# Weight casts of a two-layer decoder: which tiles are cast straight into the ring, and when the others are cast

### What does this kernel compute?

```python
z = x @ w_in                       # (B, L, 2576), columns split among the mixers
y_a = a_b * causal_dwconv(a_c * a_h)              # short gated conv
o, new_s = gla(q, k, v, log_a, s0)                # gated linear attention
y_c = silu(LN(causal_dwconv31(c_a * sigmoid(c_g)) + b))
y_d = u * (tril(W_s) @ LN(v) + b)                 # u, v = split(gelu(z_d))
y = concat(y_a, y_b, y_c, y_d) @ w_out
x = layer_norm(ALPHA * x + y, ln1_g, ln1_b)
h = jnp.square(jax.nn.relu(x @ w_ff1)) @ w_ff2    # d_ff = 4096
x = layer_norm(ALPHA * x + h, ln2_g, ln2_b)
```

### What was edited?

- DIRECT gets the first two tiles of w_out in layer 0 and all sixteen feed-forward tiles of layer 1: they are cast into the ring at their first use (block 4), and the image is stored from there.
- The ahead casts ("wx") of layer 1 are then seven (five of w_in, two of w_out) in place of 23; they are issued at three stages of blocks 1, 2 and 3 in place of eight.
- The remaining six early casts ("wy") stand 19 us later in the list, and two constants of the mixer's fourth part are loaded at a stage of their own ("dl").
- The mixer of block 7 is cut before its stage sg: the first part is woven into block 5 as before, the rest into block 6.
- In the last block the last down-projection works row chunk by row chunk (both column halves of a chunk, then the next chunk).

```diff
@@ -75,7 +75,7 @@
 
 
 FIRST_CASTS = [0, 1] + ff_tiles(0)
-DIRECT = [("f", 0, j) for j in FIRST_CASTS[8:]]
+DIRECT = [("f", 0, j) for j in FIRST_CASTS[:2] + FIRST_CASTS[8:]] + [("f", NSB, j) for j in ff_tiles(NSB)]
 PLACE = {t: ("fr", i) for i, t in enumerate(FRING)}
 PLACE.update({t: ("mr", i) for i, t in enumerate(MRING)})
 DEPTH_OF = {"fr": 3, "mr": 2}
@@ -160,7 +160,7 @@
 
     if stage[0] in ("pause", "cpad"):
         return 4.0 if stage[0] == "pause" else 3.0
-    if stage[0] in ("sd", "sg"):
+    if stage[0] in ("sd", "sg", "cout"):
         return 2.0
     if stage[0] == "turn":
         return 3.5
@@ -181,7 +181,7 @@
         for c in range(n):
             out += ([("pause", k)] if c == 0 else []) + [("turn", k, c)] + ([("xr", k, c + 2)] if c + 2 < n else [])
     if k % NSB == 0:
-        out += [("mcon", k), ("dw", k)] if k else []
+        out += [("mcon", k), ("dw", k), ("dl", k)] if k else []
     if s:
         i = out.index(("turn", k, 4))
         out[i:] = [("v", k, 0), ("v", k, 1)] + out[i:] + [("lr", k), ("v", k, 2), ("gate", k)]
@@ -224,6 +224,8 @@
 
 
 def dn_stages(k, q):
+    if k == NBLK - 1 and q == 3:
+        return [("dn", k, q, ch, c) for c in range(nchunks(k)) for ch in range(2)]
     return [("dn", k, q, ch, c) for ch in range(2) for c in range(nchunks(k))]
 
 
@@ -277,6 +279,10 @@
     return u[0] + u[1] + u[2] + d[0] + u[3] + u[4] + d[1] + u[5] + u[6] + d[2], u[7], d[3]
 
 
+
+SPLIT = ("sg", NBLK - 1, 0)
+
+
 def all_stages():
 
 
@@ -287,6 +293,7 @@
     out = m0[:i] + spread(m0[i:], turns, 1, 0.4) + op_stages(0)
     m1 = [x for x in m1 if x not in turns]
     out += spread(m1[:9], [("tr", 0, c) for c in range(nchunks(0))], 6, 1) + weave(fs[:20], m1[9:])
+    rest = []
     for k in range(NBLK):
         if k:
             fs, ups, dn = ff_parts(k)
@@ -299,8 +306,11 @@
             ops = op_stages(k + 1)
             n = len(ops) // 2
             ms = ms[:i] + ops[:n] + ms[i:j] + ops[n:] + ms[j:]
+            if k + 3 == NBLK:
+                i = ms.index(SPLIT)
+                ms, rest = ms[:i], ms[i:]
         elif k + 1 < NBLK:
-            ms = [("pause", k), ("pause", k)] + op_stages(k + 1)
+            ms = rest + [("pause", k)] + op_stages(k + 1)
         out += weave(fs, ms) + ups
         n = nchunks(k + 1) if k + 1 < NBLK else 0
         out += spread(dn, [("tr", k + 1, c) for c in range(n)], len(dn) - n - 1, 1)
@@ -317,6 +327,7 @@
     for c in range(4):
         later(0.0, "al", 0, c)
     later(0.0, "mcon", 0)
+    later(0.0, "dl", 0)
     for i, t in enumerate([("m", 0, 0), ("m", 0, 1)] + FRING[:3]):
         later(0.0, "ws", 0, t)
         for c in range(4, NACC):
@@ -324,8 +335,8 @@
                 later(0.0, "al", *CHUNKS[c])
     later(40.0, "ln", 0, 0)
     later(90.0, "ln", 0, 1)
-    for j in FIRST_CASTS[:8]:
-        later(0.0, "wy", 0, j)
+    for j in FIRST_CASTS[2:8]:
+        later(19.0, "wy", 0, j)
     for s in stages:
         while todo and min(todo)[0] <= now:
             x = min(todo)
@@ -399,16 +410,16 @@
         for t in last.get(s, ()):
             if tile_after(t):
                 todo.append((now if tile_after(t) in DIRECT else max(now, use[tile_after(t)] - 16.0), tile_after(t)))
-        out += [("ws", 0, t) for t in first.get(s, ()) if t in DIRECT]
+        out += [("ws", t[1], t) for t in first.get(s, ()) if t in DIRECT]
         if s[0] == "dn" and 0 < s[1] < NSB and s[2:] in CASTS_AT:
-            i = (s[1] - 1) * 8 + CASTS_AT.index(s[2:])
-            if i < 23:
+            i = (s[1] - 1) * 3 + CASTS_AT.index(s[2:])
+            if i < 7:
                 out.append(("wx", s[1], i))
     return out
 
 
 
-CASTS_AT = [(0, 0, 3), (0, 1, 1), (0, 1, 3), (1, 0, 1), (1, 0, 3), (1, 1, 1), (1, 1, 3), (2, 0, 1)]
+CASTS_AT = [(0, 1, 1), (1, 0, 3), (2, 0, 1)]
 CHUNKS = [(k, c) for k in range(NBLK) for c in range(nchunks(k))]
 STAGES = with_transfers(with_followers(all_stages()))
 
@@ -1597,7 +1608,7 @@
                         pool.wait_ge(*got(*last_use(tile_before(tile))))
                         if cast_in(tile_before(tile)):
                             pool.wait_ge(*at(name + "s", tile_before(tile)))
-                    pool.e.dma_start(out=wbuf(tile).ap(0, [[n, 8], [1, n]]), in_=wsrc(0, tile)).then_inc(*up16("c" + name, tile))
+                    pool.e.dma_start(out=wbuf(tile).ap(0, [[n, 8], [1, n]]), in_=wsrc(layer(k), tile)).then_inc(*up16("c" + name, tile))
                 elif stage == "xr":
                     c, = a
                     i = ROW_SEQ["turn", k, c]
@@ -1617,7 +1628,7 @@
                     i, = a
                     tile = ("m", 4, i) if i < 5 else ("f", 4, i - 5)
                     n = wcols(tile)
-                    pool.wait_ge(*got("dn", k, *CASTS_AT[i % 8]))
+                    pool.wait_ge(*got("dn", k, *CASTS_AT[i % 3]))
                     pool.e.dma_start(out=DAP(wc_d, (23 + i) * 128 * WCOLS, [[WCOLS, 128], [n, 8], [1, n]]), in_=wsrc(1, tile)).then_inc(*up16("wx%d" % i, 1))
                 elif stage == "dw":
                     l = layer(k)
@@ -1662,7 +1673,7 @@
                     if k:
                         sp.wait_ge(*got("gate", k - 1, 0))
                     sp.e.dma_start(out=gw2.c(0, 128, parts=16), in_=DAP(gw2_d, l * 16 * 128, [[128, 16], [1, 128]])).then_inc(*up16("gw2", l))
-                elif stage == "dw":
+                elif stage == "dl":
                     if l:
                         sp.wait_ge(*at("yd", k - 1, len(pairs(k - 1)) - 1))
                     sp.e.dma_start(out=dlng.c(0, 512), in_=DAP(dln_d, l * 512, [[0, 128], [1, 512]])).then_inc(*up16("dconst", l, 0))
@@ -1675,8 +1686,8 @@
                     sp.wait_ge(*got(*last_use(before)))
                     if cast_in(before):
                         sp.wait_ge(*at(slot_of(before)[0] + "s", before))
-                    t0 = (tile[0], 0, tile[2])
-                    if l or not cast_in(t0):
+                    t0 = (tile[0], NSB * l, tile[2])
+                    if not cast_in(t0):
                         sp.wait_ge(*at("wx%d" % (image_of(tile) % 23), l))
                     else:
                         sp.wait_ge(*at(slot_of(t0)[0] + "s", t0))
```

### What did one profiled run look like?

One profiled execution on the slowest core, in us unless ns is written; L12 is line 12 of the kernel. 1 busy time (PEld: TensorE's weight loads), 2 busy tenths in 40 slices (PEclk: granted clock), 3 DMA queues, 4 the chain that ended last, 5 costly groups with the idle time before them and its releaser, 6 DMA issues.

```text
span 1831.7 us, 28187 instructions; the slowest of 8 cores (1821.0 to 1831.7 us)
## 1 busy us (share of the span) xinstructions
PE 1647.7 (90%) x9238; PEld 812.9 (44%) x9238; DVE 854.8 (47%) x1796; ACT 711.2 (39%) x1314; POOL 155.3 (8%) x172
## 2 busy tenths in 40 slices
PE   4677999998977898999999998999898889999995
PEld 2333444444443444444445453454444344444452
DVE  3534536542563255654455353553455525365325
ACT  3234344352521453425353362435353145236233
POOL 2101011110110010110101010000100000000001
PEclk9988999999998999999999998999999889999998
DMA  9999678787889369998999357424732315534332
GB/s 190 203 161 200 193 142 179 175 193 205 175 148 162 71 185 215 235 154 191 234 211 146 102 161 239 166 88 144 232 120 81 121 50 184 209 123 177 116 115 81
DMA packets 103564, 296.51 MB, mean 162 GB/s; under 512 B 16960, under 2 KB 67040, under 8 KB 79328
## 3 DMA queue, kind: packets, MB, share of 16 engines
q1 hardware_dynamic: 49056, 238.72, 39.9%
q0 software_dynamic: 53664, 55.64, 26.3%
q10 hardware_dynamic: 704, 0.35, 0.1%
HBM read 314.97 MB, written 68.62 MB: 209 GB/s over the span
## 4 chain that ended last, share of the span: by engine, by line
PE 67%; DMA 10%; DVE 10%; issue 7%; ACT 5%; POOL 0%; DVEq 0%; another core or an unknown queue 0%; ACTq 0%; SPq 0%; POOLq 0%
PE pst L790 41%; PE pst L1040 22%; DVE s_acc L1287 3%; DMA s_mr<-wc 3%; DMA s_fr<-w_in 2%; DMA s_fr<-wc 2%; DMA x<-s_acc 2%; DMA yp<-s_acc 1%; ACT s_sring L1247 1%; DMA ngs<-scr 1%; PE pst L1021 1%; ACT L1209 1%; ACT s_ymix L1216 1%; DVE s_acc L1290 1%; DVE s_hbuf L1575 0%
## 5 line engine op out<-in xcount | busy, mean ns | idle before, releaser
L1040 PE MATMUL pst<-s_fr,s_hbuf 128*128 128x512 bf16 x2176 | 509.2, 385 | 13.3 <-DMA s_fr<-wc 9.9
L790 PE MATMUL pst<-s_xbF,s_fr 128*128 128x512 bf16 (+1 forms) x2560 | 511.9, 353 | 6.0 <-ACT s_sring L1247 5.1
L790 PEld LDWEIGHTS pst<-s_xbF,s_fr 128*128 128x128 bf16 x2560 | 230.4, 99 | 246.1 <-issue 22.3
L1247 ACT ACTIVATE s_sring<-pst 128x512 f32<-128x512 f32 x320 | 168.6, 531 | 432.1 <-PE pst L790 357.4
L1040 PEld LDWEIGHTS pst<-s_fr,s_hbuf 128*128 128x128 bf16 x2176 | 211.6, 99 | 261.2 <-issue 35.4
L790 PE MATMUL pst<-s_xbM,s_mr 128*128 128x512 bf16 (+3 forms) x1280 | 256.2, 350 | 21.5 <-DMA s_mr<-wc 7.8
L1582 DVE SCALAR_TENSOR_TENSOR s_acc<-s_acc,pst 128x512 f32<-128x512 f32 x204 | 139.5, 686 | 195.7 <-PE pst L1040 195.7
L790 PEld LDWEIGHTS pst<-s_xbM,s_mr 128*128 128x128 bf16 (+1 forms) x1280 | 114.3, 98 | 148.3 <-issue 35.6
L1575 DVE TENSOR_TENSOR s_hbuf<-s_sring 128x512 bf16<-128x512 f32 x120 | 73.4, 611 | 195.5 <-ACT s_sring L1247 195.5
L790 PE MATMUL pst<-s_mr,s_ymix 128*128 128x512 bf16 x544 | 128.1, 384 | 5.9 <-ACT s_ymix L1216 5.9
L1642 POOL TENSOR_TENSOR s_fst<-s_fst,s_cNH 128x1 f32<-128x1 f32 x68 | 59.7, 877 | 748.2 <-DVE s_fst L1280 748.2
(11 more groups left out here) (164 smaller groups left out, 1228.5 us busy)
## 6 DMA issues: line engine op xcount, KB each, us to landing
s_fr<-wc SPq DMA_DIRECT2D x118, 1024.0 KB, 8.2
s_mr<-wc SPq DMA_DIRECT2D x44, 1024.0 KB, 10.8
wc<-w_ff POOLq DMA_DIRECT2D x22, 1024.0 KB, 41.6
wc<-s_fr SPq DMA_DIRECT2D x13, 1024.0 KB, 12.0
s_fr<-w_ff POOLq DMA_DIRECT2D x10, 1024.0 KB, 13.9
x<-s_acc SPq DMA_DIRECT2D x17, 512.0 KB, 4.5
s_acc<-x SPq DMA_DIRECT2D x17, 512.0 KB, 7.9
s_acc<-xp SPq DMA_DIRECT2D x16, 512.0 KB, 12.3
```

The lines of the kernel that those rows point to most:

```text
L790: ins = pe.e.matmul(out, lhsT, rhs, start=start and i == 0, stop=stop and i == len(pieces) - 1, **kw)
L1040: ins = pe.e.matmul(b.c(0, 512), hidden(k, q, hc, c * 128, 128), w.c(hc * 512, 512), start=hc == 0, stop=hc == 7)
L1247: act.e.activation(r.c(0, tn), bank("up", k, q, hc, t).c(0, tn), AF.Relu).then_inc(*free("up", k, q, hc, t))
```

### How fast was the old version?

| | kernel before |
|---|---|
| time, median of 3 | 1823.55 us |
| profiled execution, time | 1833.31 us |
| profiled execution, span of the slowest core | 1831.7 us |
| TensorE matmuls busy | 1647.7 us, 90% |
| VectorE busy | 854.8 us, 47% |
| ScalarE busy | 711.2 us, 39% |
| GpSimd busy | 155.3 us, 8% |
| queue of SP (loads, stores) | 238.72 MB, 39.9% of 16 DMA engines' span |
| queue of GpSimd (casts, rows) | 55.64 MB, 26.3% |
| chain that ended last | PE 67%, DMA 10%, DVE 10%, issue 7%, ACT 5% |

### Faster or slower?

Slower: a run takes 0.98% more time than it did.

The changed kernel takes 1843.14 us (median of 4 runs, 1842.88 to 1847.19), the kernel before 1825.6 us beside it: ratio 1.0098, 95% interval [1.0072, 1.0124]. It is slower by about 1%. Some executions take longer, at a lower granted clock of one die's cores: medians here are of all runs, ratios and intervals leave such executions out. The profiled execution of before was one of its longer ones (time 1833.31 us), so the medians lie further apart, 17.5 us. The cores of this execution of the changed kernel differ by up to 27 us; where it matters, the text says what the other cores show.

A forecast was written before the change was run, and what follows sets the result against it. The prediction took TensorE's busy time plus its waits to set the end. It added 57 us of losses to 1823.5 us and took off 32 us of gains: 1848 us, range 1812 to 1880, slower at 0.69.

The forecast's parts named there:

- The image for dv has no lead left: Block 4's dv stages: image cast in block 2 just before use, so TensorE sits out cast and load, about 32 us.
- The second w_out tile: Block 4's second projection tile, cast in block 3 with some 12 us of stages ahead of use: about 20 us more.
- SP, while it waits for an image, holds up the ring, 5 us: SP queue: waiting for an image delays the ring's other loads, some 5 us lost.
- The sixteen casts into the ring cost nothing: Second layer, block 4: casts land in 13.9 us as in block 0, two tiles of work hide them, no cost.
- Mixer of block 7 cut in two, 10 us: Rest of block 7's mixer woven into block 6 fills idle at and about 1400 to 1500 us: 10 us gained.
- Row-wise last stages, 7 us: End of kernel: row-wise last dn stages take 7 of the 20 us without matmuls.
- The start, 10 us: Direct first projection tiles and later casts give back perhaps 10 of the 16 us idle at 100 to 150 us.
- Other DMA waits, 5 us: DMA waits other than those named, no place given: 5 us gained.
- The strongest case for the other side, 1811 us: Lone casts land in about 14 us, two stalls cost 35 us, start gives 25, gains 47: 1811 us.

### Why was the prediction right, and why its terms were not?

The changed kernel is slower by about 1% (1843.1 against 1825.6 us, ratio 1.0098 [1.0072, 1.0124]); 1848 us was predicted, in a range of 1812 to 1880. The main cause is two waits of TensorE for DMA: 16.0 us for the weight tile of the dv stages (the fifth of w_in, in block 4's mixer), whose image was cast to DRAM too late, and 21.5 us at the layer boundary, where the second layer's casts into the ring fall on its rows' stores and loads and a row stands queued behind a cast. Together with a third wait of 2.7 us and with what followed from them they cost 43.3 us in the profiled executions; 33.6 us came back elsewhere, about 15 of them because fewer casts run ahead. With the seven images cast earlier alone the kernel took 0.9958 of the time before, with the first four tiles of block 4 alone cast ahead again 1.0007, and with the second layer's casts into the ring undone, which sets the old cast stages back too and so removes both waits, 0.9865 (1811.1 us).

- **The image for dv has no lead left: right, its size half.** The prediction read from the order of stages that the cast of this image would be issued right ahead of its use. It was issued at 755.8 us, TensorE's last work before dv was a matmul at 755.1, and dv ran at 771.4. The wait was put at 32 us, from an estimate of 22 us for a lone cast and the median 10.8 us of a load; cast and load took 9.6 and 5.8 us. The median of 41.6 us that stood behind the estimate holds six casts of the start (160.9 us in the median); the 23 casts of blocks 1 to 3 took 13.7 to 56.9 us before, with up to four within 20 us and a DMA share of 0.98 from 700 to 800 us, where it is 0.48 in the changed kernel. The wait of 16.0 us cost 18.3 us, since the matmuls behind it took another 2.3 us more than usual. Casting the images earlier removed it on all cores and brought the depthwise conv of block 4, which follows dv, 15.3 us forward.
- **The second w_out tile: right in kind, far too large.** 20 us were expected; it waited 2.7 us, because cast and load took 9.4 and 6.2 us against 13 us of stages ahead. From the depthwise conv to the last down-projection ahead of the boundary the changed kernel lost 4.7 us in all.
- **SP, while it waits for an image, holds up the ring, 5 us: hardly there.** Behind the late images no core of the changed kernel waited for a tile of the other ring for more than 0.2 us.
- **The sixteen casts into the ring cost nothing: wrong, the step that failed.** The prediction put them at nothing because the same casts land in 13.9 us in block 0. But block 4 begins where the second layer's rows are stored and loaded again. The DMA engines are full there from 1100 to 1150 us (share 1.05, before 0.54 in the last 30 us), a cast that lands in 14.0 us in the median took 41.3 us, and the row behind it in the same queue 44.1 us. Waits of 28.9 us stand there, against 8 to 9 us before; from the last 40 down-projection matmuls ahead of the boundary (1066.1 us before, 1070.5 changed) to the v projection behind it the changed kernel lost 20.3 us. With the first four tiles of block 4 cast ahead again, the wait for the row went on all cores, 13.2 us of waits were left, and the ratio fell from 1.0098 to 1.0007. The Trainium skill, page DMA: Bandwidth & Descriptors, sections Queues, rings and completion order and Two DMAs through the same engine are not ordered, says that an engine takes turns between queues and that descriptors of one queue start in order. The trace agrees with the order in one queue: three rows landed 2.6, 3.1 and 3.7 us after the cast ahead of each; no run here tests the turns between queues.
- **Mixer of block 7 cut in two, 10 us: about right.** From behind the boundary to the last up-projection the changed kernel is 10.9 us shorter (629.0 in place of 639.9 us). Without the casts into the ring it is 16.3 us shorter, so the casts of block 4 seem to take some 5 us of what the cut gives; the cut was not undone by itself, so that it makes the gain is argued from the place alone.
- **Row-wise last stages, 7 us: 4.** From the last up-projection to the end it is 50.6 us in place of 54.6, and 50.5 to 50.8 in all kernels with the change. The last two chunks still go through their norms one after the other behind the last matmul.
- **The start, 10 us: hardly.** Block 1's stages begin about 3 us earlier (435.1 against 438.4 us), but at 438.7 and 437.0 in two other kernels with the same start; TensorE's waits for projection tiles loaded from images in the first 220 us are 7.8 us, before 6.6.
- **Other DMA waits, 5 us: about 15.** This was the largest gain and the most underrated: with three ahead casts a block in place of eight, the store of the sample state in block 1 took 4.2 us in place of 12.8, and by block 2 the kernel led by 18.6 us. With eight a block put back and the rest of the change kept, the lead was 0.7 us. Casting five of the seven images in block 1 kept it, 15.6 us.

The sum was 57 us lost and 32 gained, 25 on balance. In the profiled executions the stretch around dv lost 18.3 us and the one from there to behind the boundary 25.0 us, 43.3 together, of which 20.3 us, those of the boundary, had not been foreseen, and 18.6 + 10.9 + 4.1 = 33.6 us came back: 9.7 us, the difference of the spans. The medians differ by 17.5 us. The losses that were named had been put at 57 us and measured 23; the boundary's 20.3 us filled part of the gap, and the gains came to the sum forecast with 15 us in place of 5 in one term and hardly any in place of 10 in another. The mechanism of the late image was right, but luck brought the total near, and the sign with it: the 23 us that were foreseen are less than the 33.6 us gained, and with the first four of the boundary's casts taken away and the wait before dv left the kernel was no slower than before (ratio 1.0007). The strongest case for the other side, 1811 us, rested on casts that land in 14 us when alone: they landed sooner still, and the kernel was slower all the same, because of the boundary, which that case had left out too.

### What carries over to other kernels?

When the number of entries in an issue list changes, recompute for each entry the stage at which it is issued against the stage that needs it: an entry can slide behind its own lead without any line about it being changed. A transfer that hides well in one block says nothing of the block where other traffic peaks; look at the DMA share of the stretch in which the new transfers will run, and at what stands behind them in the same queue. And a median of transfer times under load is not the time of a lone one, here 41.6 against 9.6 us; ask first which transfers are in the median.

### What did the runs show of the hardware?

A row of 256 KB behind a cast in GpSimd's queue took 44.1 us, where the rows issued at 1086 and 1088 us took 5.1 and 6.1 us; the first of these stood behind a cast too, but one that landed in 8.9 us. A cast from DRAM to DRAM of a 1 MB image took 9.4 to 9.6 us with no other cast in flight, and the casts into SBUF issued at 1071 and 1080 us 9.1 and 8.9 us; with the DMA engines full a cast into SBUF took 41.3 us. HBM reads fell from 314.97 to 296.10 MB with eighteen images (sixteen of block 4, two of w_out in layer 0) no longer read back, and that bought nothing at the place where the DMA engines were full.
